# Far values by way of the context: V projected for 256 near tokens, probabilities times x for the far ones

### What does this kernel compute?

```python
DILATED_CONFIGS = ((128, 1), (512, 4), (2048, 16))

def hybrid_mixer(h, w_in, mix_conv_w, attn_out_g, conv_out_g, w_out):
    proj = h @ w_in
    q, k, v, gate_b, gate_c, u = jnp.split(proj, [...], axis=-1)
    attn = dilated_attention(heads(q) * (HEAD_DIM ** -0.5), heads(k), heads(v))
    attn = group_rmsnorm(attn, attn_out_g, N_HEADS)
    y = gate_b * causal_dwconv(gate_c * u, mix_conv_w)
    y = group_rmsnorm(y, conv_out_g, N_CONV_GROUPS)
    return jnp.concatenate([attn, y], axis=-1) @ w_out

def reference(x, ...):
    h = rmsnorm(x, norm1_g)
    x = x + hybrid_mixer(h, ...)
    h = rmsnorm(x, norm2_g)
    x = x + conv_glu_ffn(h, ffn_up, ffn_conv_w, ffn_down)
    return rmsnorm(x, final_norm_g)
```

### What was edited?

- K is built while x arrives, in eight banks: four pairs of heads by two halves of the window. The sum of squares goes in ahead of the last three banks. Then V is built for the last 256 tokens alone.
- The scale of each token (the root of its mean square) is no longer multiplied into V, but into the probabilities.
- For the far tokens, the probabilities of all eight heads (32 queries of one residue each, 256 columns) multiply rows of x, loaded a second time with the tokens on the partitions (x_far). A residue group's 192 tokens are three halves of 64 rows. The result, one vector of 1024 for each query and head (context), then goes through the raw Wv in plain float32 in the value step, into the same PSUM tile as the near tokens.
- The near scores are made as 64x32 tiles, one for each residue group of queries; the scores of the two halo tokens are made once for all pairs, in four column groups.
- The conv projections and queries take the place of K between the softmax steps. One ring of 21 weight slots serves all projections. Every tensor gets a fixed place in SBUF, those that TensorE touches at multiples of 512 bytes.

```diff
 def mixer_steps(NJ):
...
+    q = [("p", "q", j) for j in range(NJ)]
+    c, u, b = ([("p", what, j) for j in range(NJ)] for what in "cub")
+    soft = lambda h: [("exp", h), ("soft", h)]
+    steps = [q[0], q[1], ("qk", 0), q[2], ("exp", 0), ("exp", 1), ("soft", 0), ("soft", 1),
+             ("qk", 1), q[3], ("exp", 2), ("exp", 3), ("tp", 0), ("soft", 2), ("soft", 3), ("tp", 1),
+             ("qk", 2), c[0], ("halo",), ("exp", 4), ("exp", 5), ("tp", 2), ("soft", 4), ("soft", 5), ("tp", 3),
+             ("qk", 3), u[0], ("softh",), ("exp", 6), ("exp", 7), ("tp", 4), ("soft", 6), ("soft", 7), b[0], ("tp", 5),
+             c[1], ("tph",), ("tp", 6), u[1], ("cst", 0), ("tp", 7), b[1], c[2], u[2], ("cst", 1), b[2], c[3], u[3], ("cst", 2), b[3]]
+    return steps
+
+
+def context_steps(KT, NJ):
+
+    steps = [("ctx", pair, m) for pair in range(2) for m in range(KT // 2)] + [("ctxend",)]
+    return steps + [("pv", 0), ("cst", NJ - 1), ("pv", 1), ("as", 0), ("pv", 2), ("as", 1), ("pv", 3), ("as", 2), ("outA", 0), ("as", 3)] + \
+        [("outA", d) for d in range(1, OUT_EARLY)]
+
+
...
+            sp.wait_ge(v_full, 2)
+            loaded = W_FIRST + W_MID
+            for n in range(2):
+                for n_w in range(loaded, loaded + 4):
+                    load_w(n_w)
+                loaded += 4
+                tiles = slice(n * (GROUPS - 1), (n + 1) * (GROUPS - 1))
+                sp.dma_start(x_far[:, tiles, :], xk[:, tiles, :]).then_inc(x_far_in[n], 16)
...
+                elif s[0] == "ctx":
+                    _, pair, m = s
+                    n = units.index(s)
+                    act.wait_ge(ctx_full, n + 1)
+                    g = 2 * pair
+                    for i in range(2):
+                        k, p = 2 * m + i, banks[ctx_banks(s)[2 * i]]
+                        ins = act.activation(context[:, k, :, g * LOT:(g + 1) * LOT], p[:, 0:LANES].rearrange("p (h i) -> p h i", h=HEADS),
+                                             ACT.Copy, scale=g1[:, k:k + 1])
+                        if pair:
+                            ins = act.activation(context[:, k, :, P], p[:, LANES:LANES + HEADS], ACT.Copy, scale=g1[:, k:k + 1])
+                    ins.then_inc(ctx_by_act, 1)
...
                     dve.wait_ge(dve_chain, inverse)
                     rows = prob[:, h % PROB_RING, :]
-                    dve.tensor_scalar(rows, rows, p_inv[:, h:h + 1], None, ALU.mult).then_inc(probs_ready, 1)
+                    if h == 0:
+                        dve.wait_ge(rstd_spread, ALL_SPREAD)
+                    dve.scalar_tensor_tensor(out=rows, in0=rows, scalar=p_inv[:, h:h + 1], in1=rstd_keys[:, :],
+                                             op0=ALU.mult, op1=ALU.mult).then_inc(probs_ready, 1)
...
                 pe.wait_ge(h_hi_made, pieces(k))
-                for t in tokens:
-                    pe.matmul(banks[t], h_hi[:, k, t * P:(t + 1) * P], wv_hi[:, n, :], start=k == 0, stop=False)
-                    pe.matmul(banks[t], h_hi[:, k, t * P:(t + 1) * P], wv_lo[:, n, :], start=False, stop=False)
+                for j in range(NJ):
+                    for hf in range(2):
+                        pe.matmul(banks[2 * j + hf], wk_hi[:, n, channels(j)], half(h_hi[:, k, :], hf), start=False, stop=False)
+                        pe.matmul(banks[2 * j + hf], wk_lo[:, n, channels(j)], half(h_hi[:, k, :], hf), start=False, stop=False)
                 pe.wait_ge(h_made, pieces(k))
-                for t in tokens:
-                    ins = pe.matmul(banks[t], h_lo[:, k, t * P:(t + 1) * P], wv_hi[:, n, :], start=False, stop=False)
-                ins.then_inc(v_step, 1)
-            n = (KT - 1) % WV_RING
-            pe.wait_ge(wv_made, KT)
-            pe.wait_ge(h_made, pieces(KT - 1))
-            for t in range(NT):
-                slots = slice(t * P, (t + 1) * P)
-                product(banks[t], (h_hi[:, KT - 1, slots], h_lo[:, KT - 1, slots]), (wv_hi[:, n, :], wv_lo[:, n, :]),
...
+            pe.wait_ge(wk_made, KT)
+            pe.wait_ge(h_made, pieces(k))
+
+            def square_sums():
+                pe.wait_ge(ss_split, 1)
+                pe.wait_ge(keys_copied, 2)
+                for hf in range(2):
+                    pe.matmul(half(score, hf), mean_parts[:, :], half(sum_hi, hf), start=True, stop=False)
+                    ins = pe.matmul(half(score, hf), mean_parts[:, :], half(sum_lo, hf), start=False, stop=True)
+                ins.then_inc(ss_full, 1)
 
             pe.wait_ge(consts, ALL_CONSTS)
+            for bank in range(2 * NJ):
+                j, hf = bank // 2, bank % 2
+                product(banks[bank], (wk_hi[:, n, channels(j)], wk_lo[:, n, channels(j)]),
+                        (half(h_hi[:, k, :], hf), half(h_lo[:, k, :], hf)), False, True).then_inc(k_full, 1)
+                if bank == SS_AFTER - 1:
+                    square_sums()
+            pe.wait_ge(rstd_ready, 1)
+            for t in range(2):
+                slots = slice(S - NEAR + t * P, S - NEAR + (t + 1) * P)
+                for k in range(KT):
+                    pe.wait_ge(wv_made, k + 1)
+                    ins = product(banks[t], (h_hi[:, k, slots], h_lo[:, k, slots]), (wv_hi[:, k, :], wv_lo[:, k, :]), k == 0, k == KT - 1)
+                ins.then_inc(v_full, 1)
...
                 elif s[0] == "qk":
                     j = s[1]
                     if j == 0:
-                        pe.wait_ge(pads_cleared, 2)
+                        pe.wait_ge(pads_cleared, 1)
+                        pe.wait_ge(keys_scaled, 2 * NJ - 1)
                     else:
                         pe.wait_ge(logits_ready, 2 * j)
-                    pe.wait_ge(ring_drained, max(number["p", "q", j], number["K", j, 1]) + 1)
-                    for h in (2 * j, 2 * j + 1):
-                        pe.matmul(banks[h % 2][:, 0:NEAR], queries[own(h), j, :], keys[own(h), j, S - NEAR:S], start=True, stop=False)
+                    pe.wait_ge(ring_drained, number["p", "q", j] + 1)
+                    for g in range(GROUPS):
+                        rows = group_rows(g)
+                        for h in (2 * j, 2 * j + 1):
+                            pe.matmul(banks[h % 2][rows, 0:NEAR], queries[own(h), j, rows], keys[own(h), j, S - NEAR:S],
+                                      start=True, stop=False)
                     for g in range(GROUPS):
                         rows = group_rows(g)
                         for h in (2 * j, 2 * j + 1):
                                             start=False, stop=True)
                     ins.then_inc(score_full, 1)
...
+                elif s[0] == "ctx":
+                    _, pair, m = s
+                    n = units.index(s)
+                    if n == 0:
+                        pe.wait_ge(turn_drained, len(tps))
+                        pe.wait_ge(logits_ready, HEADS)
+                    elif n == 1:
+                        pe.wait_ge(ring_drained, before_ctx)
+                    else:
+                        wait_unit(pe, n - 2)
+                    if m == 0:
+                        pe.wait_ge(x_far_in[pair], 16)
+                    places = ctx_banks(s)
+                    low, high = slice(0, HD), slice(HD, P)
+                    even, odd = 2 * pair, 2 * pair + 1
+                    rounds = [((low, even, 0), (high, odd, 0)), ((high, even, 0), (low, odd, 1)), ((low, even, 1), (high, odd, 1))]
+                    for r, (for_even, for_odd) in enumerate(rounds):
+                        for i in range(2):
+                            k = 2 * m + i
+                            if r:
+                                pe.wait_ge(ctx_round, 4 * n + 2 * (r - 1) + i + 1)
+                            for (rows, g, c), p in ((for_even, banks[places[2 * i]]), (for_odd, banks[places[2 * i + 1]])):
+                                tile = (GROUPS - 1) * pair + g % 2 + c
+                                width = LANES + (0 if g < 2 else 2 * HEADS if (g, c) == (3, 0) else HEADS)
+                                ins = pe.matmul(p[:, 0:width], x_far[rows, tile, k * P:(k + 1) * P], far_T[rows, c, g, 0:width],
+                                                start=r == 0, stop=r == 2)
+                            if r < 2:
+                                ins.then_inc(ctx_round, 1)
+                    ins.then_inc(ctx_full, 1)
                 elif s[0] == "pv":
 
                     j = s[1]
-                    pe.wait_ge(turn_drained, max(tp_number[t] for t in (("tph",), ("tp", 2 * j), ("tp", 2 * j + 1))) + 1)
+                    wait_unit(pe, len(units) - 2)
+                    p = pv_banks[j]
                     if j == 0:
-                        pe.wait_ge(v_scaled, NJ - 1)
-                        pe.wait_ge(halo_logits, 1)
-                    else:
-                        pe.wait_ge(pv_drained, j)
-                    order = [NT - 2, NT - 1, *range(NT - 2)]
-                    for t in order:
-                        held, seen = turned(t)
```

(192 more changed lines are left out.)

501 lines of the change are left out of this document (245 added, 256 removed).

### What does the profiler show before the change?

How to read it: one execution, slowest core, us unless ns; L and a number is a source line. 1 busy time by engine, 2 the same in 40 slices (tenths; PEclk the granted TensorE clock), 3 DMA queues, 4 the chain that set the end, 5 groups by cost and what they waited for, 6 DMA issues and landing times.

```text
span 275.4 us, 4867 instructions; the slowest of 8 cores (274.2 to 275.4 us)
## 1 busy us (share of the span) xinstructions
PE 268.5 (97%) x1933; PEld 239.8 (87%) x1933; DVE 160.9 (58%) x391; ACT 97.8 (36%) x194; POOL 5.7 (2%) x20
## 2 busy tenths in 40 slices
PE   8999999999999999999999999999999999999992
PEld 8888888888687886889999999999999999999981
DVE  3696571393634325442331359997777777877772
ACT  4783360611230202252233452442423324223262
POOL 2000000050000000000000000000000000000000
PEclk9999999999999999999999999999999999999998
DMA  7999997383211050599998799999999999733002
GB/s 204 268 277 254 304 343 271 104 248 123 71 43 42 2 152 2 162 284 323 350 336 264 212 287 308 334 247 339 335 342 331 343 299 326 240 100 131 0 0 77
DMA packets 16950, 59.76 MB, mean 217 GB/s; under 512 B 1888, under 2 KB 2336, under 8 KB 16800
## 3 DMA queue, kind: packets, MB, share of 16 engines
q1 hardware_dynamic: 16640, 58.99, 68.6%
q10 hardware_dynamic: 288, 0.46, 0.5%
HBM read 58.92 MB, written 0.52 MB: 216 GB/s over the span
## 4 chain that ended last, share of the span: by engine, by line
PE 96%; DVE 1%; ACT 1%; issue 1%; POOL 0%; ACTq 0%; POOLq 0%
PE score L958 29%; PE bank L958 15%; PE bank L894 7%; PE bank L896 7%; PE bank L895 7%; PE score L894 2%; PE bank L919 2%; PE bank L923 2%; PE bank L920 2%; PE score L896 2%; PE score L895 2%; PE score L919 2%; PE score L923 2%; PE score L920 2%; PE bank L901 2%; PE bank L1063 2%
## 5 line engine op out<-in xcount | busy, mean ns | idle before, releaser
L958 PEld LDWEIGHTS score<-h_norm,b_early 128*128 128x128 f32 x320 | 37.2, 190 | 0.7
L958 PE MATMUL score<-h_norm,b_early 128*128 128x130 f32 x320 | 37.4, 274 | 0.0
L674 DVE TENSOR_TENSOR wd_lo<-wd_raw,wd_hi 128x1024 fp32r<-128x1024 f32 x21 | 25.6, 1219 | 0.0
L554 ACT ACTIVATE act_z<-z_g 128x128 f32<-128x128 f32 x22 | 6.8, 310 | 49.3 <-DVE z_g L721 49.3
L521 ACT ACTIVATE wd_hi<-wd_raw 128x1024 fp32r<-128x1024 f32 x22 | 22.9, 1042 | 0.0
L958 PEld LDWEIGHTS bank<-h_norm,b_early 128*128 128x128 f32 x160 | 18.6, 190 | 0.3
L894 PE MATMUL bank<-wd_hi,a_hi 128*128 128x512 f32 x44 | 18.8, 428 | 0.0
L958 PE MATMUL bank<-h_norm,b_early 128*128 128x130 f32 x160 | 18.7, 274 | 0.0
L896 PE MATMUL bank<-wd_hi,a_lo 128*128 128x512 f32 x44 | 17.4, 395 | 0.0
L895 PE MATMUL bank<-wd_lo,a_hi 128*128 128x512 f32 x44 | 17.2, 390 | 0.0
L894 PE MATMUL bank<-h_hi,wk_hi 128*128 128x512 f32 x40 | 16.1, 403 | 0.0
(11 more groups left out here) (207 smaller groups left out, 531.4 us busy)
## 6 DMA issues: line engine op xcount, KB each, us to landing
b_early<-in_wb SPq DMA_DIRECT2D x37, 512.0 KB, 15.0
wd_raw<-in_wd SPq DMA_DIRECT2D x22, 512.0 KB, 12.4
b_late<-in_wb SPq DMA_DIRECT2D x15, 512.0 KB, 15.0
a_ring<-in_wa SPq DMA_DIRECT2D x8, 512.0 KB, 7.4
b_early<-in_wa SPq DMA_DIRECT2D x8, 512.0 KB, 15.5
x_raw<-in_xt SPq DMA_DIRECT2D x7, 512.0 KB, 6.3
wk_raw<-in_wk SPq DMA_DIRECT2D x4, 512.0 KB, 6.2
bias<-in_bias SPq DMA_DIRECT2D x1, 2048.0 KB, 10.5
```

The source lines that it names most:

```text
L554: act.activation(act_z[:, i % 2, :], z["g"][:, i % 2, :], ACT.Silu).then_inc(silu_done, 1)
L674: dve.tensor_tensor(wd_lo[:, n], wd_raw[:, n], wd_hi[:, n].bitcast(F32), ALU.subtract).then_inc(wd_made, 1)
L958: ins = pe.matmul(p, tile[:, k, :], rhs(k), start=first and k == ks[0], stop=last and k == ks[-1])
```

### How fast was the old version?

| | before |
|---|---|
| time, median of three runs | 277.38 us (277.04 to 277.41) |
| span of the profiled execution, slowest core | 275.4 us |
| spans of the eight cores | 274.2 to 275.4 us |
| TensorE matmul busy | 268.5 us (97%) |
| VectorE busy | 160.9 us (58%) |
| ScalarE busy | 97.8 us (36%) |
| GpSimd busy | 5.7 us (2%) |
| DMA | 59.76 MB, mean 217 GB/s |

### What did the forecast say?

TensorE was taken to set the end, with 96% of the chain of waits. The terms -33.6 + 26 + 4.5 - 1.5 + 3 gave -1.6 us; the forecast was 275.5 us, range 269 to 282 us, chance of faster 0.55.

### What happened to the run time?

The edit saved 3.0% of the run time.

The changed kernel takes 268.93 us, median of four runs (268.85 to 268.94), against 277.38 us for the kernel before beside it: a ratio of 0.970, 95% interval 0.9685 to 0.9714, so 8.5 us or 3.0% faster.

What follows compares the result with a forecast made beforehand.

Steps and rivals of the forecast that it cites:

- V for 2 of 8 tiles, K moved, wait ahead of V: TensorE projections: 144 of V's 192 matmuls go, 33.6 us less; K stays 192; 1 us of stall ahead of V.
- context (V's far values by way of x): Far tokens on TensorE: 48 pairs of 64-row matmuls, 24 us, and 2 us for waits between rounds.
- value step: TensorE behind the context: from 1.3 us to about 2.4 us a head pair, 4.5 us more in four.
- scores and halo scores: TensorE scores ahead of the softmax: near and halo scores in more tiles that overlap, 1.5 us less.
- waits of TensorE between softmax steps: Softmax steps without K between them: 2 us of stalls, an estimate.
- the price of a context pair: Far context on TensorE: 0.5 us estimated for each pair of 64-row matmuls in a steady stream.
- waits between rounds: Within the far context on TensorE: 2 us added to the 24 us of its pairs.
- K and the wait ahead of V: Projections: K's matmuls stay 192, paced by x; V waits 1 us for the root of all tokens.
- the bases: Aligned SBUF addresses: may trim matmuls a little; nothing counted for them.
- The way to the other side: Context pairs overlap no better than near scores: 0.64 us each, 31 us in all, kernel about 281 us.

### Why was the prediction wrong, and where it was right?

It forecast 275.5 us, 1.9 us faster, in a range of 269 to 282 us; 268.93 us is 8.5 us faster and just below the range. The direction held, the size did not. Its terms add up to 1.6 us faster, 275.8 us, so 0.3 us of the forecast have no term. The terms against the two traces, by the start times of TensorE's matmuls:

| term | forecast | measured |
|---|---|---|
| V for 2 of 8 tiles, K moved, wait ahead of V | -33.6 + 1 | -34.4 |
| context (V's far values by way of x) | +26 | +21.1 |
| value step | +4.5 | +4.4 |
| scores and halo scores | -1.5 | -2.2 |
| waits of TensorE between softmax steps | +2 | +1.0 |
| remainder | 0 | +1.6 |
| sum | -1.6 | -8.5 |

The first row is 56.55 us after (6.38 to 62.93 us) against 90.9 us before for V (45.35), the sums (0.93) and K (44.63). The waits are 1.5 us after less 0.5 us before. The remainder is what is left to 8.5 us. By the same start times it lies in the query and conv projections (29.1 to 29.6 us), the transposes (3.9 to 4.35 us), the output projection (+0.2 us), the 0.2 us between the last context pair and the value step, and the small sums (+0.1 us). More transposed halo columns, the changed order and first matmuls behind a change of form may be behind it; no run took them apart.

**The main cause.** V's projection of the 768 far tokens was worth 34.3 us of TensorE time, and what took its place cost 21.1 us for the context and 4.4 us in the value step. Both sides are TensorE time, TensorE sets the end, and the MLP behind them did not change (110.1 us both times), so the difference reached the end whole. The context is that cheap because the two 64-row halves of the array work at once: with both matmuls of a pair put on the same half the kernel took 280.9 us in its one run, slower than before the change (277.2 us), and with full-height matmuls in place of the halves 275.6 us. So half-height tiles without the overlap lose by the trade, and full-height ones keep 1.6 us of its 8.5 us.

**The step that failed: the price of a context pair.** The context is a row of 48 pairs of 64-row matmuls, one matmul of a pair on each half of the array's rows. The prediction took 0.5 us a pair in a steady stream, between one record's 0.43 us and the 0.64 us that two near scores took to the next scores, and added 2 us for waits between rounds: 26 us. The trace has 0.43 to 0.44 us a pair and no gap: 21.1 us. That is 4.9 us of the 6.9 us between the sum of the terms, -1.6 us, and the measured -8.5 us. The lower bound was right by luck: it was the length of one record, of which a pair has four, and a record's length is not the distance between starts (in the changed kernel a record of the context lasts 0.38 us and a pair starts each 0.43 us). The 0.64 us was no price of a stream. It is the near scores' 64x128 tiles followed by far scores in 64x32 tiles. Where all are 64x32, the same columns took 0.46 us, and with the near scores alone put back to 64x128 it was 0.63 us again. In the context only two pairs took longer: the first, behind a 128x128 projection, 0.53 us (103.95 to 104.48), and the last, ahead of the value step's 128x64 tiles, 0.65 us (124.65 to 125.30). The Trainium skill, TensorEngine Tiling (Array Packing), Key Properties, says that a change of tiling mode, not just of tile, drains TensorE. By that rule a change is paid once, and nothing inside a stream; the traces agree, with 0.1 and 0.2 us at these two places and none between.

**The waits between rounds** were counted as cost and cost nothing. A matmul that adds to a bank which the other half wrote last waits for it, but the other bank pair's 0.43 us lies between. The kernel without these waits, in full-height form, took what its matmul count gave (about 275.5 us worked out ahead, 275.6 us measured). The Trainium skill, TensorEngine Tiling (Array Packing), Gotcha 1: PSUM Pressure, says that different row tiles cannot use one PSUM bank at the same time and software has to see to it; that the waits are needed was not tried here.

**The softmax stretch** was given 2 us of stalls with K gone from between its steps and got 1.0 us more than before. With projection tiles of 1.8 to 1.9 us between the steps TensorE waited only twice, 0.3 and 1.2 us. The longer wait was for a copy out of a transpose bank by ScalarE, which stood behind a square in ScalarE's list, and that waited 1.64 us for VectorE; whether another order takes it away was not tried.

**The scores** gained 2.2 us, not 1.5 us: 0.7 us by the near tiles, 0.1 us by the far ones, the rest by the halo scores in four column groups, made once (1.22 us) and not once a pair (4 x 0.67 us, from 114.49 to 115.16 us).

**K and the wait ahead of V** came out lower. K's matmuls were counted as unchanged and took 0.5 us less (44.6 to 44.2 us), now in one stretch and not cut up by other work; the wait for the root of the squares cost 0.5 us, not 1 us.

**Right** were the bound (TensorE, 90% of the chain after), the saving on V to within 1 us (34.3 us for 33.6), the value step to within 0.1 us, the MLP unchanged, and nothing for the bases: with every address 224 bytes further the kernel took 268.9 us, the same. The way to the other side, pairs at 0.64 us, did not come. It was also priced too low: 48 x 0.64 us and the same 2 us of waits are 6.7 us more than 26 us, so about 282 us and not 281 us.

**Open:** at the end of V's build its 512-column matmuls started 0.233 us apart before, and 0.227 to 0.229 us apart after, worth about 1 us over the old V. The shift of every address did not bring the 0.233 us back (V took 11.0 us with it and without), and what made the difference was not found.

### What carries over to other kernels?

Where TensorE is the bound, count columns streamed, and count a pair of matmuls on opposite row halves once: a low-use operand (far values that each query group touches a quarter of) can be cheaper to contract first with the probabilities and project after. Take the price of such a pair from the distance of starts in a stream of the same tile form, not from a stretch that ends in another form. A wait within TensorE was free here, where another bank's pair of the same length lay between.

### What did the runs show of the hardware?

- Matmuls on opposite 64-row halves overlapped as neighbours also where they weren't written as a pair: with both matmuls of a pair on one half, record starts were 0.11 us apart at a change of half and 0.22 us within one half, and the first record of the new half started (109.17 us) ahead of older ones of the other half (109.38 us).
- A float32 matmul of 256 columns takes 0.43 us whether it has 64 rows or 128; only a partner on the other half makes it cheaper.
- Ahead of far scores in 64x32 tiles, eight near tiles of 64x32 took 0.46 us where two of 64x128 took 0.63 us. A stream of 64x128 pairs at 0.43 us paid 0.1 us at its start, behind 128x128 matmuls, and 0.2 us at its end, ahead of 128x64 ones.
- Every SBUF base 224 bytes off its multiple of 512 changed the time by less than 0.1 us.
